# A hybrid attention block on eight cores: eight early x buffers and early rotary tables in the first slots, a third buffer for rotary tables, another unit order and moved small work in the dilated stage

### What is the reference?

```python
a = rms_norm(h, g_mix)
qa, ka, va, qd, kd, vd, gate_na, gate_dil = split(a @ w_in)      # NA: 8 heads of 64; dilated: 12 heads of 64
y_na  = neighborhood_attention(qa, ka, va, rpb)                  # 8x16 window on a 64-wide grid, relative bias
y_dil = dilated_attention(rotary(qd, positions), rotary(kd, positions), vd)
        # groups (window, dilation) = (128,1), (512,4), (2048,16), 4 heads each;
        # the three groups are merged with weights proportional to their softmax denominators
h = h + (sigmoid(gate_na) * (y_na @ w_branch_na) + sigmoid(gate_dil) * (y_dil @ w_branch_dil)) @ w_out
h = h + square(relu(rms_norm(h, g_mlp) @ w_up)) @ w_down
h = h + sigmoid(rms_norm(h, g_ple) @ w_ple_gate) * (p @ w_ple_proj)
out = rms_norm(h, g_final)
```

### What does the change do?

- First slots: x goes through eight buffers at first (four of them in space that the NA bias takes later), then four, in place of three. The gain row g_mix comes as a full 128-row input in place of a partition broadcast. The NA bias of the first pair is loaded by POOL's queue after tile 7 is normalized. Transposes of tiles below 20 go to the OB banks, V projections of the first three slots to the SC banks; aTb is split in six.
- Rotary tables: positions come as an input of full rows, their angles are computed by DVE in the prologue and slots 1 to 3, the sines by ACT after slot 3 (before: DVE in slots 12 to 17, ACT after slot 17), and four DMAs keep them (before: sixteen). The attention output waits for the tables to be kept, since it takes over their space.
- Weight conversions (POOL-issued DMAs, fp32 to bf16 in DRAM): five in slots 4 to 8, eight as before in slots 10 to 31, and two instead of three per dilated unit.
- Dilated stage: a third table buffer, and tables are asked for three chunks ahead instead of two; three exponential buffers instead of four; VLAG 8 instead of 9; DVE does one half of the add for chunks 5, 6, 7 and sets the ones in vd (before: POOL); rotary stands ahead of the mask in DVE's order; the second head pair takes the groups in the order (1, 2, 0) instead of (2, 1, 0), so its first accumulation waits for less of the output of the first pair.

```diff
-DIL_ORDER = (2, 1, 0)
+DIL_ORDER = ((2, 1, 0), (1, 2, 0))
-VLAG = 9
+VLAG = 8
+BOTH = (5, 6, 7)
...
+def x_buf(t):
+    return t if t < 8 else (t - 8) % 4
+def x_last(t):
+    return t - 8 if t < 12 else t - 4
...
+def cs_buf(dc):
+    return dc % 2 if dc < 6 else (dc - 6) % 3
+def cs_last(dc):
+    return dc - 2 if dc < 8 else dc - 3
...
             def load_norm_x(t):
                 if t < NT:
-                    i = xr.take(w, t)
-                    e.dma_start(out=xb[i][:], in_=x_d[t * 128:(t + 1) * 128, :]).then_inc(x_in[i].up(("x", t), by=16), 16)
+                    i = x_buf(t)
+                    w.wait_ge("free", "x", x_last(t))
+                    e.dma_start(out=xall[i][:], in_=x_d[t * 128:(t + 1) * 128, :]).then_inc(x_in[i].up(("x", t), by=16), 16)
...
             def keep_cs(half, tab):
                 w.wait_ge("cso", half, tab)
-                for q in range(4):
-                    src = cst_out[2 * half + tab][32 * q:32 * q + 32, :].unsqueeze(1).broadcast_to([32, 4, 512])
-                    e.dma_start(out=cs_d[2 * q + half, :, :, tab, :].rearrange("r f j -> f r j"), in_=src).then_inc(
-                        cso_out.up(("cs_kept",), by=16), 16)
+                e.dma_start(out=cs_d[half].rearrange("r q f a j -> (q f) r a j")[:, :, tab, :],
+                            in_=(rc, ang)[tab][half][:, :].unsqueeze(1).broadcast_to([128, 4, 512])).then_inc(
+                    cso_out.up(("cs_kept",), by=16), 16)
...
             def load_cs(dc):
                 if dc < N_DIL:
                     _, _, g, n = unit(dc)
-                    i = csr.take(w, dc)
+                    i = cs_buf(dc)
                     w.wait_ge("biased", 32 * 2 + 31, 1)
                     w.wait_ge("cs_kept")
-                    e.dma_start(out=cs[i][:, :, :], in_=cs_d[n].rearrange("r f a t -> (r f) a t")).then_inc(cs_in[i].up(("cs", dc), by=16), 16)
+                    if dc == 8:
+                        w.wait_ge("na_end")
+                    else:
+                        w.wait_ge("free", "cs", cs_last(dc))
+                    if i < 2:
+                        e.dma_start(out=cs[i][:, :, :], in_=cs_d[n % 2, :, n // 2]).then_inc(cs_in[i].up(("cs", dc), by=16), 16)
+                    else:
+                        for a in range(2):
+                            e.dma_start(out=tables[2][a], in_=cs_d[n % 2, :, n // 2, :, a, :]).then_inc(
+                                cs_in[i].up(("cs", dc), by=16), 16)
...
             load_norm_x(0)
+            e.dma_start(out=gmix[:], in_=gmix_d[:, :]).then_inc(gmix_in.up(("gmix",), by=16), 16)
             e.dma_start(out=identb[:], in_=identb_d[:, :]).then_inc(ident_in.up(("ident",), by=16), 16)
-            e.dma_start(out=gmix[:], in_=grows_d[0:1, :].partition_broadcast(128)).then_inc(gmix_in.up(("gmix",), by=16), 16)
-            for t in range(1, 7):
+            for t in range(1, 8):
                 load_norm_x(t)
-            e.dma_start(out=cst[:], in_=cst_d[:, :]).then_inc(const_in.up(("const",), by=16), 16)
+                if t == 2:
+                    e.dma_start(out=cst[:], in_=cst_d[:, :]).then_inc(const_in.up(("const",), by=16), 16)
+                    load_pos(0)
+            load_pos(1)
...
             for dc in range(NLAG + 1, N_DIL + DLAG + 2):
-                load_cs(dc + 2)
+                if dc == NLAG + 1:
+                    load_cs(dc + 2)
+                load_cs(dc + 3)
...
             def rotate(dc):
                 u, P, g, n = unit(dc)
                 d = DILS[g]
-                for half in range(2):
+                for half in range(1 if dc in BOTH else 2):
...
-            for i in range(6):
-                e.memset(vd[i][:], 1.0).then_inc(pool_done.up(("vd_ones", i)), 1)
...
+                if 4 <= m < 9:
+                    convert(m - 4)
                 if 10 <= m < 32 and m % 3 == 1:
-                    convert((m - 10) // 3)
+                    convert((m - 10) // 3 + 5)
...
-                if 8 <= dc < N_DIL and dc % 8 in (2, 3, 5):
-                    convert(9 + 3 * (dc // 8 - 1) + (2, 3, 5).index(dc % 8))
+                if 8 <= dc < N_DIL and dc % 8 in (2, 4):
+                    convert(14 + 2 * (dc // 8 - 1) + (2, 4).index(dc % 8))
...
             def first_acc(dc):
...
                     if P == 1:
-                        w.wait_ge("y", "dil", 23, hi)
+                        w.wait_ge("y", "dil", 23 if n % 2 else 19, hi)
...
+            def add_half(dc):
+                n = unit(dc)[3]
+                w.wait_ge("na_end")
+                w.wait_ge("t", dc, 1)
+                o = AB[:, 1, :].rearrange("p (r j) -> p r j", r=16)[:, :, 32 * n:32 * n + 32]
+                a = tt_[tr_.held(dc, 1)][:, 0, :].rearrange("p (j r) -> p r j", r=16)
+                b = tt_[tr_.held(dc, 0)][:, 1, :].rearrange("p (j r) -> p r j", r=16)
+                e.tensor_tensor(out=o, in0=a, in1=b, op=ALU.add).then_inc(
+                    dve_done.up(("rot", dc, 1), ("free", "t", dc, 0), ("free", "t", dc, 1)), 1)
...
             for dc in range(NLAG + 1, N_DIL + DLAG + 1):
                 for hs in range(2):
                     x = 2 * (dc - DLAG) + hs
+                    if dc < N_DIL:
+                        rotary(dc, hs)
+                    if hs and dc in BOTH:
+                        add_half(dc)
+                    if dc == NLAG + 2 and hs:
+                        ones()
                     if 0 <= x < 2 * N_DIL:
                         dil_mask(x)
-                    if dc < N_DIL:
-                        rotary(dc, hs)
```

More of the change, by code:

```diff
@@ L98, in _prep_shared @@
     for P in range(2):
-        for k, g in enumerate(DIL_ORDER):
+        for k, g in enumerate(DIL_ORDER[P]):
             h0 = 4 * g + 2 * P
@@ L219, in dil_pieces @@
     if (4 * n + 4) % bps == 0:
-        return 512, 448, [(0, 4 * n + 2, 192, 256), (256, 4 * n + 3, 320, 192)]
-    return 512, 512, [(0, 4 * n + 2, 192, 256), (256, 4 * n + 3, 320, 192), (448, 4 * n + 4, 448, 64)]
+        return 256, 448, [(0, 4 * n + 2, 192, 256), (256, 4 * n + 3, 320, 192)]
+    return 256, 512, [(0, 4 * n + 2, 192, 256), (256, 4 * n + 3, 320, 192), (448, 4 * n + 4, 448, 64)]
 def unit(dc):
     u = dc // 8
-    return u, u // 3, DIL_ORDER[u % 3], dc % 8
+    return u, u // 3, DIL_ORDER[u // 3][u % 3], dc % 8
+def cs_buf(dc):
+    return dc % 2 if dc < 6 else (dc - 6) % 3
+def cs_last(dc):
+    return dc - 2 if dc < 8 else dc - 3
 def early_gates(dc, hs):
@@ L289, in build_program @@
             aT = sb(mix, "aT", [128, 8, SEQ], BF16)
-            PT = [sb(mix, f"PT{i}", [128, 2, 512], BF16) for i in range(4)]
+            with ExitStack() as phs:
+                sin2 = sb(phs, "sin2", [128, 512], F32)
+            PT = [sb(mix, f"PT{i}", [128, 2, 512], BF16) for i in (3, 0, 1, 2)]
+            PT = PT[1:] + PT[:1]
+            with ExitStack() as pht:
+                ang = [sb(pht, f"ang{i}", [128, 512], F32) for i in range(2)]
+                rc = [sb(pht, "rc0", [128, 512], F32)]
             recip = [sb(mix, f"recip{i}", [128, 512], F32) for i in range(2)]
             yst = [sb(mix, f"yst{i}", [128, 512], BF16) for i in range(2)]
-            dmask = sb(mix, "dmask", [128, 1024], BF16)
+            dmask = sb(mix, "dmask", [128, 768], BF16)
             with ExitStack() as phn:
+                with ExitStack() as phx:
+                    xe = [sb(phx, f"xe{i}", [128, D], F32) for i in range(4)]
                 bias0 = sb(phn, "bias0", [128, 2, 4, NA_TAB], F32)
@@ L297, in build_program @@
                 vst = [sb(phn, f"vst{i}", [128, 4, 4, 192], BF16) for i in range(2)]
-                aTb = [sb(phn, f"aTb{i}", [128, 8, 4, 128], BF16) for i in range(2)]
+                aTb = [sb(phn, f"aTb{i}", [128, 8, 128], BF16) for i in range(6)]
                 with ExitStack() as phb:
@@ L301, in build_program @@
                 with ExitStack() as phf:
-                    xb = [sb(phf, f"xb{i}", [128, D], F32) for i in range(3)]
+                    xb = [sb(phf, f"xb{i}", [128, D], F32) for i in range(4)]
                     junk = sb(phf, "junk", [128, D], BF16)
@@ L312, in build_program @@
                 vv = [sb(phn, f"vv{i}", [128, 4, 192], BF16) for i in range(6)]
+                with ExitStack() as pha:
+                    posi = [sb(pha, f"posi{i}", [128, 512], I32) for i in range(2)]
+                    kf = sb(pha, "kf", [128, 512], F32)
+                    ki = sb(pha, "ki", [128, 512], I32)
+                    rc.append(sb(pha, "rc1", [128, 512], F32))
                 bz = [sb(phn, f"bz{i}", [128, 2, 480], F32) for i in range(2)]
                 osb = [[sb(phn, f"osb{hi}_{i}", [128, 512], F32) for i in range(2)] for hi in range(2)]
[L315 to L322, removed]
             with ExitStack() as phd:
@@ L325, in build_program @@
                 cs = [sb(phd, f"cs{i}", [128, 2, 512], F32) for i in range(2)]
+                cos2 = sb(phd, "cos2", [128, 512], F32)
```

(130 more changed lines are left out.)

53 lines of the change are left out of this document (26 added, 27 removed).

### What did one profiled run look like?

The page is one execution under the profiler, slowest core; times in us unless marked ns, Lnnn a source line. Parts: engine busy times, 40 slices in busy tenths (PEclk is TensorE's granted clock), DMA queues, the critical chain, the costliest instruction groups (busy, mean ns, idle before and its releaser), DMA issues.

```text
span 2339.3 us, 36672 instructions; the slowest of 8 cores (2293.9 to 2339.3 us)
## 1 busy us (share of the span) xinstructions
PE 2124.5 (91%) x12464; PEld 1039.9 (44%) x12464; DVE 1040.0 (44%) x1480; ACT 823.6 (35%) x1352; POOL 672.4 (29%) x673
## 2 busy tenths in 40 slices
PE   4777788768988887999999999999999999999898
PEld 2333444335554553444444444444444444444343
DVE  4554867634864563423423422432432432431424
ACT  4445777414344363222322321321321331330322
POOL 4441323754466323202302401401401400400301
PEclk9988989889998998999999999999999999999999
DMA  7635998587767648744655565565574674464543
GB/s 213 194 86 140 184 225 169 120 145 167 159 146 163 135 127 280 218 172 145 190 223 163 168 242 166 154 242 143 170 250 154 144 274 154 135 239 160 147 154 99
DMA packets 155973, 406.92 MB, mean 174 GB/s; under 512 B 77072, under 2 KB 101648, under 8 KB 126992
## 3 DMA queue, kind: packets, MB, share of 16 engines
q1 hardware_dynamic: 82000, 350.55, 45.1%
q0 software_dynamic: 6208, 37.23, 11.1%
q10 hardware_dynamic: 67584, 16.79, 4.6%
HBM read 370.44 MB, written 67.11 MB: 187 GB/s over the span
## 4 chain that ended last, share of the span: by engine, by line
PE 73%; DMA 8%; issue 5%; DVE 4%; ACT 3%; POOL 3%; SPq 3%; DVEq 0%; ACTq 0%; POOLq 0%
PE bank L1097 19%; PE bank L1111 19%; PE bank L1125 5%; PE bank L1135 4%; PE bank L1058 4%; PE bank L1063 4%; DMA s_cs<-cs_keep 3%; PE bank L947 3%; PE bank L857 2%; PE bank L1071 2%; PE bank L933 2%; PE bank L867 2%; DMA y_keep<-s_yst 2%; SPq L507 2%; DVE s_bz L1429 1%
## 5 line engine op out<-in xcount | busy, mean ns | idle before, releaser
L1111 PE MATMUL bank<-s_slot,s_uT 128*128 128x512 bf16 x2048 | 443.3, 379 | 0.0
L1097 PE MATMUL bank<-s_cT,s_slot 128*128 128x512 bf16 x1792 | 387.9, 379 | 0.0
L1111 PEld LDWEIGHTS bank<-s_slot,s_uT 128*128 128x128 bf16 x2048 | 200.4, 98 | 241.6
L790 POOL TENSOR_SCALAR s_stat<-s_stat 128x1 f32<-128x1 f32 x96 | 27.7, 289 | 950.3 <-ACT s_junk L1316 947.4
L1603 DVE TENSOR_TENSOR s_uT<-s_sg 128x512 bf16<-128x512 f32 x256 | 177.2, 692 | 269.2 <-ACT s_sg L1349 269.2
L1316 ACT ACTIVATE s_junk<-s_hh 128x1024 bf16<-128x1024 f32 x96 | 101.3, 1055 | 547.4 <-DVE s_hh L1581 513.5
L1581 DVE TENSOR_TENSOR s_hh<-bank,s_hh 128x512 f32<-128x512 f32 x128 | 88.3, 690 | 417.0 <-PE bank L1111 373.6
L1097 PEld LDWEIGHTS bank<-s_cT,s_slot 128*128 128x128 bf16 x1792 | 175.3, 98 | 211.4
L1349 ACT ACTIVATE s_sg<-bank 128x512 f32<-128x512 f32 x256 | 152.8, 597 | 302.1 <-PE bank L1097 298.6
L709 POOL TENSOR_TENSOR s_AB<-s_t 128x512 bf16<-128x512 f32 x96 | 170.3, 1795 | 172.3 <-DVE s_t L1487 132.4
L933 PE MATMUL bank<-s_aT,s_wdl 128*128 128x512 bf16 x768 | 194.0, 400 | 18.1 <-DVE s_t L1487 13.4
(11 more groups left out here) (105 smaller groups left out, 2657.5 us busy)
## 6 DMA issues: line engine op xcount, KB each, us to landing
s_slot<-wSb SPq DMA_DIRECT2D x192, 1024.0 KB, 6.2
wSb<-wS POOLq DMA_DIRECT2D x24, 1024.0 KB, 13.4
s_cs<-cs_keep SPq DMA_DIRECT2D x48, 512.0 KB, 6.2
s_xb<-x SPq DMA_DIRECT2D x32, 512.0 KB, 5.1
s_hh<-x SPq DMA_DIRECT2D x8, 2048.0 KB, 16.9
out<-s_hh SPq DMA_DIRECT2D x32, 512.0 KB, 8.9
s_bias<-rpbx SPq DMA_DIRECT2D x8, 1472.0 KB, 15.9
aT_keep<-s_aT SPq DMA_DIRECT2D x8, 1024.0 KB, 8.4
```

Of the source, the lines that this page charges most:

```text
L1097: m = e.matmul(bk[:, :], lhsT=wu[:, fc % 4, kc, :], rhs=(cT if g < NG - 1 else mxT)[:, kc, :], start=(kc == 0), stop=(kc == 7))
L1111: m = e.matmul(bks[tt][:, :], lhsT=uT[:, fc, tt * 128:(tt + 1) * 128], rhs=wd[:, k, :], start=(fc == 0), stop=(fc == 31))
```

### How long did it take before?

| | |
|---|---|
| time, median of 3 runs | 2340.84 us (2339.65 to 2375.07) |
| the profiled execution | 2340.39 us, span 2339.3 us on core 7, the slowest |
| spans of the 8 cores | 2293.9 to 2339.3 us |
| mean granted clock of the cores | 0.963 (core 7) to 0.976 |
| PE busy over the span | 2124.5 us (91%) |
| DVE, ACT, POOL busy | 1040.0, 823.6, 672.4 us |

### Did it help?

Run time went up by 1.3%.

The change made the kernel slower: 2372.96 us (median), against 2340.24 us for the kernel before; the ratio is 1.0128, with a 95% interval of 1.0078 to 1.0178, that is some 30 us. The medians are over all four runs of each kernel, one of which was in the slower state for each; the ratio compares the other three. The profiled execution took 2361.63 us; its eight spans are 2331.2 to 2360.6 us, their granted clock 0.955 to 0.964.

A forecast was written before the change was run, and what follows sets the result against it. The prediction took PE waiting in the mixing stage, ahead of 1000 us, to set the span, with the PE-bound stage behind untouched. Its sum was 2341 - 25 - 7 - 14 - 4 + 5 = 2296 us, range 2258 to 2337 us.

The forecast's parts named there:

- this wait of POOL: Dilated stage: POOL's waits for the arrangement of AB were to stay; only 7 of 24.6 us of DVE's waiting for POOL's adds would go.
- The third buffer and the fewer conversions: Dilated stage: tables asked for one chunk earlier, fewer conversions beside them; 25 of DVE's 33.6 us of table waits removed.
- First slots and tables: Ahead of the dilated stage: x loads running ahead 14 us, angles and sines moved out 4 us, prologue angles and conversions returning 5.
- The five weight conversions moved to slots 4 to 8: First slots: five conversions beside the V traffic were to cost 2 us.
- The way to the other side that was named: Angles ahead of early tiles, early conversions delaying V, three exponential buffers: waits costing the gains and 10 us more, 2350 us.
- POOL's relief: Dilated stage, first unit: POOL loses the memsets and three adds, removing 7 of 24.6 us of DVE's waiting for its adds.

### Why was the prediction wrong?

- **What was forecast, and the main cause.** 2296 us, a gain of 45 us, was forecast; the change took 2373 us, some 30 us more than before. The cause is the new order of the rotary tables in DRAM: a load of 512 KB became four blocks of 32 rows and ran on 4 of the 16 DMA engines, at 98 to 103 GB/s and a DMA share of 0.25 to 0.26. That order alone, put into the kernel before, made it 4.1% slower (1.0407, 1.0354 to 1.0461; some 95 us). With the order alone taken out of the change (the loads put back to blocks of 128 rows, the tables kept by sixteen DMAs as before), the kernel took 0.9789 of the time before (0.9732 to 0.9846), a gain of 49 us.
- **The step that failed.** The prediction put the new table layout at nothing, without a reason: no term of its sum deals with it, neither with the DMAs that write the tables nor with the loads that read them for each of the 48 chunks. On that footing it argued that a third table buffer and fewer conversions beside the loads would remove 25 of DVE's 33.6 us of waiting for tables. The bytes of a load are the same, but the diff shows the outermost dimension of its access pattern going from 128 to 4. DVE's wait for tables rose to 73 us in the slowest core (in the median core from 14 to 67).
- **The loss reaches work that the diff left alone.** The arrangement of the tile AB (the DMAs that rearrange rotated q and k into qd and kd) spans all 16 engines and stands behind the table loads in SP's queue. Twelve engines finish their parts, and four have tables ahead of theirs: its DMAs land after 8.8 us (median) and up to 22.1 us, before 5.9 and 12.8. POOL, which refills AB, waited 36 us for it before and 95 us after in the median core, and PE waited for rotary products 39 and 77 us: 38 of the 40 us that the dilated stage lost. The prediction held that this wait of POOL stays as it was; that came true only with the loads put back (36 us).
- **The third buffer and the fewer conversions: 25 us in the sum.** With the loads put back, taking the third buffer away cost some 11 us (0.9838 against 0.9789 of the time before; the first MLP matmul 12.5 us later), and a third weight conversion per unit, as before, cost the dilated stage 20 us. Either brings DVE's wait for tables in the median core from 1 us back to about 30, so both are needed for DVE not to wait. (A chunk takes 8 us in the kernel before, 48 in 393 us, not the 7 that the prediction took for it.) The mechanism of the term is right once a load runs on all engines. But a microsecond of DVE's waiting is not one of PE's: in the slowest cores DVE's wait falls by 36 us (39.2 to 3.3) with the third buffer, PE's for rotary products by 13 (28 + 3 to 11 + 7).
- **First slots and tables.** The sum gave 14 + 4 - 5 = 13 us for these; the change stands 9 us ahead at the first rotary product, 12 us with the loads put back. That the sum came near is luck, two errors that cancel. The five weight conversions moved to slots 4 to 8, in the sum at 2 us, cost 19: with them put back where they were, the first rotary product starts 31 us ahead of the kernel before, where the sum without them had 15. Beside them one x tile, the keeping of the tables and the loading of V come late. The angles do stand ahead of tile 0 in DVE's order; it comes 3.4 us later, for which 3 us were allowed.
- **The way to the other side that was named** (angles, early conversions, three exponential buffers) made no net loss: all three stand in the kernel that is 49 us faster than before. What it said of the early conversions (that they delay V) was right as a mechanism, and 19 us were lost beside them, but they are won back in the dilated stage: the first MLP matmul starts at 904.6 us without the early conversions and at 903.6 with them.
- **What stays open.** With the loads put back the dilated stage gains 31 us between the first rotary product and the first MLP matmul, where the sum had 25 + 7. Taken back one at a time, the third buffer is worth 11 of them and the fewer conversions 20; that these add up was not tested, so what POOL's relief (7 us in the sum), the sooner V and the new unit order bring is not known. Nor was the keeping of the tables in slot 4 tested by itself.

### What carries over to other kernels?

Read the outermost dimension of every DMA access pattern that a diff touches: two table loads with the same bytes in rows of 4 KB differed by a factor of 2.5 in GB/s here (103 and 258), the one with an outermost dimension of 4, the other with 128. A layout that makes a rare write cheap (4 DMAs for 16) is judged by the read that happens for each of 48 chunks. In the profile the bad load shows as a flat DMA share of 0.25 in a short window, which is 4/16, and part of its cost as a longer landing of other DMAs in the same queue. And a transfer moved out of one stage is not free in the other: look for what waits on a DMA there.

### What was not expected of the hardware?

- A DMA over 16 engines ends with its slowest share: between 558 and 562 us the arrangement ran on at a share of 0.25, about four engines busy, while the table rows ahead of it had gone through four engines only.
- Conversions of weights in DRAM cost time wherever they were put: five of them 19 us ahead of the dilated stage, and 20 us within it, through other DMAs that came late beside them (x, V and kept tables in the one, rotary tables in the other).
